# Hybrid attention step: product pieces behind the scores, two exponentials before the copies, stick multiplication on VectorE

**Trace summary.** How to read it: one execution, slowest core, us unless ns; L and a number is a source line. 1 busy time by engine, 2 the same in 40 slices (tenths; PEclk the granted TensorE clock), 3 DMA queues, 4 the chain that set the end, 5 groups by cost and what they waited for, 6 DMA issues and landing times. The chain is left out here.

```text
span 3879.1 us, 53489 instructions
## 1 busy us (share of the span) xinstructions
PE 3581.8 (92%) x19553; PEld 2728.5 (70%) x19553; DVE 2475.0 (64%) x4512; ACT 1063.7 (27%) x2223; POOL 161.0 (4%) x232
## 2 busy tenths in 40 slices
PE   4999998999879999999969999989998799999995
PEld 2554555656549999999935555555555699999994
DVE  3288996575655566665636899947645566665665
ACT  3111121565632111111111112145554311111112
POOL 0000000000500000000000000000024000000000
PEclk7999998999989999999989999998999899999997
DMA  4111213111001111111011221141100111111101
GB/s 167 68 41 64 70 36 125 54 56 50 20 11 60 49 49 49 32 49 49 12 63 55 70 67 47 43 139 60 48 12 23 44 49 49 32 49 49 49 28 46
DMA packets 216658, 206.69 MB, mean 53 GB/s; under 512 B 23846, under 2 KB 193158, under 8 KB 214430
## 3 DMA queue, kind: packets, MB, share of 16 engines
q1 hardware_dynamic: 216478, 204.36, 16.3%
HBM read 159.41 MB, written 44.91 MB: 53 GB/s over the span
## 5 line engine op out<-in xcount | busy, mean ns | idle before, releaser
L1620 PE MATMUL psum<-h_split,gate_up_split 128*128 128x352 f32 x6336 | 1019.9, 322 | 43.9 <-DVE gate_up_split L1734 43.9
L1620 PEld LDWEIGHTS psum<-h_split,gate_up_split 128*128 128x128 f32 x6336 | 1011.8, 188 | 48.1 <-issue 47.1
L883 PE MATMUL psum<-arena 128*128 128x512 f32 (+4 forms) x2304 | 756.9, 487 | 0.0
L1764 DVE TENSOR_TENSOR arena<-arena,psum 128x352 f32<-128x352 f32 x1056 | 513.7, 522 | 318.1 <-PE psum L1620 318.1
L883 PEld LDWEIGHTS psum<-arena 128*128 128x128 f32 (+1 forms) x2304 | 413.4, 181 | 329.8 <-issue 291.4
L1620 PE MATMUL psum<-hid_split,down_split 128*128 128x352 f32 x3168 | 523.0, 325 | 11.1 <-DVE down_split L1734 11.1
L1620 PEld LDWEIGHTS psum<-hid_split,down_split 128*128 128x128 f32 x3168 | 516.6, 190 | 11.6 <-issue 11.6
L1022 DVE MAX8 top<-arena 128x8 f32<-128x384 f32 (+6 forms) x394 | 346.7, 880 | 13.5
L1023 DVE MATCH_REPLACE8 arena<-top,arena 128x384 f32<-128x384 f32 (+6 forms) x394 | 339.0, 860 | 0.0
L1504 DVE CUSTOM_DVE_ANT_0 arena<-psum,arena 128x128 f32<-128x128 f32 (+8 forms) x288 | 194.4, 705 | 178.8 <-PE psum L1259 83.5
L1705 ACT CAST hid_split<-hidden 128x1056 fp32r<-128x1056 f32 x44 | 47.3, 1076 | 834.5 <-DVE hidden L1749 834.5
(11 more groups left out here) (139 smaller groups left out, 2891.5 us busy)
## 6 DMA issues: line engine op xcount, KB each, us to landing
gate_up_raw<-in_w_gate SPq DMA_DIRECT2D x44, 512.0 KB, 3.8
gate_up_raw<-in_w_up SPq DMA_DIRECT2D x44, 512.0 KB, 4.8
down_raw<-in_w_down SPq DMA_DIRECT2D x44, 512.0 KB, 3.5
arena<-in_w_in SPq DMA_DIRECT2D x24, 768.0 KB, 6.9
arena<-k_turned SPq DMA_DIRECT2D x8, 1184.0 KB, 5.6
k_turned<-arena SPq DMA_DIRECT2D x72, 128.0 KB, 2.2
q_turned<-arena SPq DMA_DIRECT2D x64, 128.0 KB, 2.1
arena<-bias_strips SPq DMA_DIRECT2D x4, 2048.0 KB, 9.9
```

Of the source, the lines that this page charges most:

```text
L883: ins = nc.tensor.matmul(m.ps[0:n, o + n0:o + n1], m.hT[:, c, c0:c0 + n], w[:, c, n0:n1], start=(c == 0), stop=(c == KC - 1))
L1620: ins = nc.tensor.matmul(out, w[i], x[k], start=(first and n == 0), stop=(last and n == 2))
L1764: nc.vector.tensor_tensor(x, x, bank(m, down_bank[p])[:, 0:PIECE], ALU.add).then_inc(s.added, 1)
```

**Timings so far.**

| what | before |
|---|---|
| median of 3 runs | 3883.35 us |
| the profiled execution: time, span | 3880.86 us, 3879.1 us |
| TensorE (PE) busy | 3581.8 us, 92% |
| VectorE (DVE) busy | 2475.0 us, 64% |
| ScalarE (ACT) busy | 1063.7 us, 27% |
| GpSimd (POOL) busy | 161.0 us, 4% |
| mean granted clock of TensorE | 0.955 |

**Task.**

```python
# stick-breaking (sb)
log_keep = where(strict, log_sigmoid(-z), 0.0)
log_between = cumsum(log_keep, axis=3, reverse=True) - log_keep
a_sb = where(strict, exp(log_sigmoid(z) + log_between), 0.0)
o_sb = einsum('bhqk,bkhd->bqhd', a_sb, v_sb)
# differential (df): two maps a head
p_df = softmax(where(chunk_ok, s_df, -inf))
o_df = einsum('bhqk,bkhd->bqhd', p_df[:, 0] - lam * p_df[:, 1], v_df)
# sparse (ds) and forgetting (fx): softmax of masked scores, times v
...
x = x + einsum('btm,md->btd', mixed, w_out)
```

**Change tried.** Four edits, all in the attention stage. The product pieces of step v are issued right behind the scores of unit v + 2 on TensorE, and added on VectorE behind the first score or scan of the step; their ranges become 21 to 44 and 60 to 83, one piece a step. Before a df unit ScalarE makes both exponentials ahead of the copies. The multiplication of sb maps moves from GpSimd to VectorE, after both scans of a unit.

```diff
@@ -1031,7 +1031,7 @@
 
 ATTEND_ORDER = ["ds", "df", "fx", "sb"]
 SLOT = dict(ds=0, df=1, fx=0, sb=1)
-FILLED = dict(ds=(21, 53), df=(60, 82))
+FILLED = dict(ds=(21, 45), df=(60, 84))
 AHEAD = 2
 FLUSH = 5
 
@@ -1080,6 +1080,9 @@
 
     def turns_at(self, v):
         u = self.unit(v)
+        g, pieces = self.fills_at(v)
+        for n in pieces:
+            yield "product", (g, n), 0, 0, (), "dve"
         for a in (u.heads if u else ()):
             s = u.st
             for t0 in range(0, len(s.blk.tiles), 4):
@@ -1090,9 +1093,6 @@
             yield "squares", e.e, 0, 0, (), "act"
         if e := self.ended_at(v - 1, "ds", "df", "fx"):
             yield "recips", e.e, 0, 0, (), "act"
-        g, pieces = self.fills_at(v)
-        for n in pieces:
-            yield "product", (g, n), 0, 0, (), "dve"
 
     def map_of(self, u, a):
 
@@ -1361,13 +1361,13 @@
 
             for v in range(-AHEAD, plan.n_units + FLUSH):
                 scores(plan.unit(v + AHEAD))
+                products(v)
                 turn_probs(plan.unit(v), 0)
                 weighted_sum(plan.unit(v - 1), 0)
                 turn_probs(plan.unit(v), 1)
                 weighted_sum(plan.unit(v - 1), 1)
                 sum_squares(plan.ended_at(v - 3, "df"))
                 turn_recips(plan.ended_at(v - 1, "ds", "df", "fx"))
-                products(v)
 
         def copy_probs(eng, op, name, u, a, sem):
             if u is None or a not in u.heads:
@@ -1419,7 +1419,7 @@
                 u, ahead = plan.unit(v + 1), plan.unit(v + AHEAD)
                 if u and u.st.g != "sb":
                     last = ahead is not None and ahead.v == plan.first_stick // 2
-                    for k in ((0, 1)[2 * c:] if last else (c,)):
+                    for k in ((0, 1)[2 * c:] if last or u.st.g == "df" else (c,)):
                         exp(u, k)
                     if last and c == 0:
                         act.preload_act_table_set("sigmoid_and_others")
@@ -1477,14 +1477,6 @@
                 square(plan.ended_at(v - 2, "df"))
                 keep_sticks(plan.ended_at(v - 2, "sb"))
 
-        @block.gpsimd
-        def _(pool):
-            for x in range(plan.first_stick, 2 * plan.n_units):
-                blk, i = units[x // 2].st.blk, x - plan.first_stick
-                pool.wait_ge(s.scanned, i + 1)
-                p = prob(x)[0:blk.rows, 0:blk.keys - 1]
-                nc.gpsimd.tensor_tensor(p, p, m.soft[0:blk.rows, i % 4, 1:blk.keys], ALU.mult).then_inc(s.weighed, 1)
-
         @block.vector
         def _(dve):
             own = Chain(dve, s.dve_steps)
@@ -1516,6 +1508,16 @@
                                              data1=m.ones[0:n, 0:1].to_broadcast([n, keys]), initial=1.0,
                                              op0=ALU.mult, op1=ALU.mult).then_inc(s.scanned, 1)
 
+            def weigh_sticks(u, c):
+
+                if u is None or u.st.g != "sb":
+                    return
+                x, n, keys = u.map0 + c, u.st.blk.rows, u.st.blk.keys
+                i = x - plan.first_stick
+                dve.wait_ge(s.scanned, i + 1)
+                p = prob(x)[0:n, 0:keys - 1]
+                nc.vector.tensor_tensor(p, p, m.soft[0:n, i % 4, 1:keys], ALU.mult).then_inc(s.weighed, 1)
+
             def combine(u):
 
                 if u is None or u.st.g != "df":
@@ -1567,15 +1569,17 @@
             for v in range(-AHEAD, plan.n_units + FLUSH):
                 scan_sticks(plan.unit(v + 1), 0)
                 score(plan.unit(v + AHEAD), 0)
+                add_products(v)
                 copy_probs(dve, nc.vector.tensor_copy, "dve", plan.unit(v), 0, s.kept_dve)
                 scan_sticks(plan.unit(v + 1), 1)
                 score(plan.unit(v + AHEAD), 1)
+                for c in range(2):
+                    weigh_sticks(plan.unit(v + 1), c)
                 combine(plan.unit(v + 1))
                 copy_probs(dve, nc.vector.tensor_copy, "dve", plan.unit(v), 1, s.kept_dve)
                 recips(plan.ended_at(v, "ds", "df", "fx"))
                 finish(plan.ended_at(v - 4, "df"))
                 normalise(plan.ended_at(v - 2, "ds", "df", "fx"))
-                add_products(v)
 
 
 
```

**Forecast.** TensorE sets the attention stage's length, run once per layer; its waits alone could give at most 35 us. Gains of 7.7 - 2 + 2.1, about 8 us a layer, 16 in all, gave 3868 us, range 3846 to 3896.

**Effect.** Run time stayed within half a per cent, down by 0.23%.

With all four edits the kernel takes 3870.61 us (median of 13 runs, 3866.84 to 3886.04), against 3880.28 us for the kernel before (13 runs, 3877.85 to 3886.09): ratio 0.9977, 95% interval 0.9969 to 0.9985, so 9.7 us less by the medians and 0.23% less by that ratio. The forecast was 3868 us. The profiled execution took 3867.68 us.

The account below looks back on a forecast made before the run.

Parts of the forecast that it names:

- Half of the three waits, 7.7 us a layer: Attention stage, TensorE: waits for score addition (5.7 us), combined maps (5.3) and before a product piece (4.4) halve, saving 7.7 us.
- the 2 us taken: Attention units: the last turning shares its bank with the product and waits for VectorE's addition, costing 2 us a layer.
- The middle stays even, since other waits end last there: Stick-breaking units: moving the multiplication from GpSimd to VectorE changes nothing in the middle, as other waits end last.
- The end saves 2.1 us: End of the stick-breaking units: TensorE's wait for the GpSimd multiplication goes, saving 2.1 us a layer.
- 3.5 us a map: Stick-breaking, VectorE: scan plus multiplication of 1024 cost about 3.5 us, less than the scan's 3.9 us beside GpSimd.
- The strongest way to the other side: Second turning waits 0.5 us for each of 48 pieces a layer: near 3915 us, partly 3895; chance of slower 0.21.

**Why the prediction came out near, and which of its steps failed.**

The forecast was 3868 us with 0.6 for faster by over 0.2%; measured were 3870.61 us, 9.7 us less than before. The direction and the size of the total held. The way there did not hold in two places, and that the total came so near is luck: the largest gain was not in the forecast's sum, and neither was the largest loss.

The attention stage of a layer handles its groups of heads in turn, and the traces are cut into a differential, a forgetting and a stick-breaking part and a tail (the last, 32-row block of stick-breaking). A step is the work from the scores of one unit (two maps of 128 query rows) to those of the next. A product piece is a 128 by 352 part of the output projection of a finished group, put between other work. In the two profiled executions, both layers together, the stick-breaking parts are 14.4 us shorter, the tails 4.6 us and the differential parts 5.3 us, and the forgetting parts are 9.2 us longer: 15.1 us less.

**The main cause.** The product pieces that fall into the large stick-breaking units no longer stand between ScalarE's copies and the next scores. That part of the attention stage fell from 88.1 to 80.9 us in each layer, in every kernel that had the new place and ranges for these pieces. It is the place and not the ranges: with the new ranges alone the part took 91.0 us. About 1.6 us of the 7.2 us is a stretch at the lower clock in the trace before: in three of the four layers traced with the multiplication or the exponentials changed alone, old place and ranges, a piece that had taken 2.7 us took 1.4 us and the part 86.5 us. A piece, 1.4 us on TensorE, cost 2.6 us at the end of a step of 896 keys, 0.8 us of it by the lower clock, and 0.3 us behind the scores. The second cause is the multiplication on VectorE: the tail behind the large units fell from 15.4 to 13.1 us in each layer; moved alone, it brought the kernel from 3882.5 to 3878.3 us. Together these two are 19.0 us. By the medians 9 us of them are missing again.

**"Half of the three waits, 7.7 us a layer" failed.** The prediction took the waits of TensorE for the score addition, for the combination of differential maps and in front of a piece (15.4 us a layer) to halve. In the first layer they came to 8.0 + 3.2 + 0 us, and with the new wait for the addition of a piece, 4.3 us instead of the 2 us taken, to 15.5 us. The wait for the score addition rose since a piece at the end of a differential step had filled just that wait: where only the place differed, both times with the new ranges, moving the pieces behind the scores took this wait from 3.5 to 8.0 us and the differential part from 138.5 and 136.4 us to 144.8 and 147.2 us. With the pieces of those units put back to the end in the kernel after, the part took 140.2 and 139.0 us instead of 143.9 and 143.0 us. That it is nevertheless 2.2 and 3.1 us shorter than before fits the new ranges, which alone took 7.6 and 9.7 us off it, and the order of the exponentials, which beside the moved pieces took off another 0.9 and 3.3 us. The order of the exponentials, forecast to help the combination, made no difference alone (3881.2 against 3882.5 us, within the interval); beside the moved pieces, with GpSimd multiplying, it took 3889.3 us down to 3883.8 us.

**"The middle stays even, since other waits end last there" failed.** It was said of VectorE's load in the stick-breaking part and held for that: with the multiplication moved alone the steps of 896 and 1024 keys kept 6.4 and 7.1 us. But the prediction booked nothing there for the pieces, and that was the largest gain. The sum of named waits could not show it: the 1.2 and 0.9 us in front of the pieces of the two long steps were in the list, but the pieces' own time, 2.7 us for one at the lower clock and 2.6 us for two, counted as busy. What shows it is the distance from scores to scores, 9.1 us with two pieces at the end and 6.35 us in the next, wider step without one.

**"The end saves 2.1 us" and "3.5 us a map" held.** The tail is 2.3 us shorter a layer, and scan plus multiplication of 1024 took 2.27 + 1.21 = 3.48 us. Beside GpSimd the scan had taken 3.90 us. The Trainium skill, in "SBUF — State Buffer", section "SBUF: two separate sides", says that VectorE and GpSimd share a pair of ports which one of them holds for a whole instruction while the other is blocked. The trace before agrees. At 768 keys the second scan of a unit had started first and kept its 1.73 us; the GpSimd multiplication that started beside it took 2.9 us, and the next one, with no scan beside it, 1.5 us:

```profile
L1486 POOL TENSOR_TENSOR arena<-arena 128x767 f32<-128x767 f32 x1 | 2.9, 2905 | 5.1 <-DVE arena L1515 5.1
L1486 POOL TENSOR_TENSOR arena<-arena 128x767 f32<-128x767 f32 x1 | 1.5, 1534 | 0.0
```

At 1024 keys both engines always had work. The 3.5 us of a GpSimd multiplication there contain its own waiting: alone it would take about 2.0 us, an estimate from the ones with no scan beside them, which grow by 0.22 to 0.23 us for 128 elements (1.08 us at 511, 1.31 at 639, 1.53 at 767). That and the scan's 2.27 us are about 4.3 us; a scan with a multiplication beside it took 3.9 us, so that the two engines ran nearly in turn.

**What was not forecast: time given back by the clock.** With the pieces of the sparse group ending at step 44 instead of 52, the last differential units leave TensorE thinner (busy 24.0 of 30 us in the first layer), and the granted clock was 0.57 in the 20 us behind them, near 1.2 GHz, where the kernel before had 1.00. The forgetting part, untouched by the change, took 93.2 us instead of 85.2 us in that layer, and 92.5 to 94.6 us in both layers in four other kernels with that range; in all five kernels with the old range it took 85.2 to 86.4 us. The link is one of likelihood: in the second layer of the kernel after TensorE was busy 22.2 of 28 us, the clock stayed at 1.00 and the part took 86.4 us. The Trainium skill, in "TensorE: Matmul & The Clock Gate", section "Part 1: The HAM clock gate", says that the array runs at 1.2 GHz or 2.4 GHz by how busy TensorE has been; the trace agrees, with 102 matmuls in those 20 us against 154 at full clock. Putting the range back cured the forgetting part (86.4 us in both layers) and brought low stretches back in the differential part; the kernel took 3869.1 us, within the intervals the same. Four arrangements of the sparse group's pieces, with equal stick-breaking parts and tails, took 3869.1 to 3871.6 us.

**The strongest way to the other side** was half seen. It had each of the 48 pieces of a layer hold up a turning by 0.5 us. The addition of a piece in VectorE's order did hold up a turning, but by 0.2 us and at 24 of the 48 pieces. (Its sum has a slip: with half the gain kept it would be 3883 + 48 - 8, near 3923 us, and not 3915 us.) The new place and ranges alone nevertheless made the kernel slower, 3889.3 us against 3882.5 us: in the trace the forgetting parts took 17.5 us more, which ate the 14.4 us of the stick-breaking part.

**What stays open.** With the multiplication put back on GpSimd and all else as after, the kernel took 3883.8 us; the tails explain 4.6 of the 13.2 us. In the two traces most of the rest is one forgetting part at the lower clock in the second layer, which the kernel after escaped. Why it escaped the runs do not show. The four longest of its 13 launches, 3874.2 to 3886.0 us, had a mean granted clock of 0.951 to 0.954 and the other nine 0.956 to 0.958, which would fit launches that did not escape, but no trace shows those. Nor is it shown why the whole kernel gained less than its attention stages: by the parts, both layers together gained 15.1 us, the profiled execution 13.2 us and the median 9.7 us. Stretches that no edit touches differ by as much: the first attention stage began between 665.7 and 670.3 us in the ten traces, and the stretch from attention to the feed-forward took 89.2 us in one layer and 92.3 us in the other in the kernel before alone, at a granted clock of 0.84 and 0.82.

**What to carry to other kernels.**

When one engine's chain through a single buffer sets the length of a step, filler work belongs behind the instruction that starts this chain and not behind the one that ends it; measure the step from start to start, since the filler itself counts as busy and no list of waits shows it. The same filler can be better at the end in another stage, where it fills the wait for a different engine, as the differential part showed with one of the two ranges, so measure the place stage by stage. And before filler is taken out of a stretch, look at the granted clock of what follows: the untouched part behind it may be the one that gets longer.

**What the runs showed of the hardware.**

- The product pieces' place and ranges, the multiplication and the exponentials, each changed alone, measured 1.0018, 0.9987 and 0.9997 of before, whose product is 1.0002; together they came to 0.9977. In the traces the granted clock of stretches differs between these kernels, so such parts cannot simply be added up.
- The granted clock was 0.57 over 20 us while TensorE was busy 19.5 of them; what was thinner was the stretch before it, 24.0 of 30 us. In the other layer it stayed at 1.00 behind 22.2 of 28 us.
- Scans of 1024 on VectorE took 2.27 us without and 3.90 us beside GpSimd's multiplication. Scans of 768 took 1.75 us without it and 1.74 us with it: there the scan had started first, and the GpSimd instruction took 2.9 us instead of 1.5 us.
